# Three constant tiles made behind the x loop on GpSimd, and one store per column half

### Which function is being tuned?

```python
def reference(x, mem, ...):                        # x (1, 512, 1024), mem (1, 256, 1024)
    cos, sin = _rope_tables(x.shape[1], x.dtype)
    h = x
    for l in range(DEPTH):                         # DEPTH is 1
        h = h + _hybrid_mixer(_rmsnorm(h, mix_norm_g[l]), w_in[l], ..., w_out[l], cos, sin)
        h = h + _memory_cross_attention(_rmsnorm(h, mem_q_norm_g[l]), mem, mem_kv_norm_g[l],
                                        w_mq[l], w_mkv[l], w_mo[l])
        h = h + _swiglu(_rmsnorm(h, ffn_norm_g[l]), w_gate[l], w_up[l], w_down[l])
    return _rmsnorm(h, final_norm_g)
```

### What does the change do?

GpSimd makes `same_row`, `ident_bf` and `own_mask` after the last sum of the x loop (k = 7) and no longer ahead of the loop. The output tensor becomes 128 rows of 512 columns, in the layout of `out_rows`, so each column half is stored by one DMA; half 0 is issued by ScalarE from its own queue, half 1 by SyncE. The host puts the two sides together.

```diff
-            for half in (1, 0):
-                sp.wait_ge(out_made[half], 1)
-                for s in range(SIDES):
-                    c = half * 256
-                    sp.dma_start(out[:, s * HALF + c:s * HALF + c + 256],
-                                 out_rows[s * OWN:(s + 1) * OWN, c:c + 256]).then_inc(stored, 16)
-            sp.wait_ge(stored, 64)
+            sp.wait_ge(out_made[1], 1)
+            sp.dma_start(out[:, 256:], out_rows[:, 256:]).then_inc(stored, 16)
+            sp.wait_ge(stored, 32)
...
-            link(pool.memset(same_row[:, :], 0.0))
-            for base in (0, OWN, -OWN):
-                link(pool.affine_select(out=same_row[:, :], ...))
-            link(pool.memset(ident_bf[:, :], 0.0))
-            for base in (0, -OWN):
-                link(pool.affine_select(out=ident_bf[:, :], ...))
-
-            link(pool.memset(own_mask[:, :], 0.0))
-            for r in range(2):
...
-            made.then_inc(own_mask_made, 1)
-            pool.wait_ge(own_mask_made, 1)
+
+            def more_constants():
+                link(pool.memset(same_row[:, :], 0.0))
+                for base in (0, OWN, -OWN):
+                    link(pool.affine_select(out=same_row[:, :], ...))
+                link(pool.memset(ident_bf[:, :], 0.0))
+                for base in (0, -OWN):
+                    link(pool.affine_select(out=ident_bf[:, :], ...))
+
+                link(pool.memset(own_mask[:, :], 0.0))
+                for r in range(2):
...
+                made.then_inc(own_mask_made, 1)
+                pool.wait_ge(own_mask_made, 1)
...
                         pool.tensor_tensor(acc[:, :], sq[:, 0, :] if k == 1 else acc[:, :], sq[:, k % 2, :],
                                            ALU.add).then_inc(x_summed, 1)
+                    if k == KD - 1:
+                        more_constants()
...
                     act.activation(out_rows[:, 0:256], out_rows[:, 0:256], ACT.Copy, scale=st(H_RSTD + LAST)).then_inc(out_made[0], 1)
+                    act.wait_ge(out_made[0], 1)
+                    act.dma_start(out[:, 0:256], out_rows[:, 0:256]).then_inc(stored, 16)
...
-    out = nc.dram_tensor("out", (OWN, D), F32, kind="ExternalOutput").ap()
+    out = nc.dram_tensor("out", (P, HALF), F32, kind="ExternalOutput").ap()
...
-    return np.concatenate([res.results[c]["out"] for c in range(NCORES)])[None]
+    rows = [np.concatenate([res.results[c]["out"][s * OWN:(s + 1) * OWN] for s in range(SIDES)], axis=1) for c in range(NCORES)]
+    return np.concatenate(rows)[None]
```

More of the change, by code:

```diff
@@ L673, in _ @@
             pool.memset(upto[0:OWN, 0, OWN:].bitcast(F32), 0.0).then_inc(upto_made, 1)
-            link(pool.memset(same_row[:, :], 0.0))
-            for base in (0, OWN, -OWN):
-                link(pool.affine_select(out=same_row[:, :], in_=same_row[:, :], compare_op=ALU.not_equal, fill=1.0,
-                                        base=base, pattern=[[-1, P]], channel_multiplier=1))
-            link(pool.memset(ident_bf[:, :], 0.0))
-            for base in (0, -OWN):
-                link(pool.affine_select(out=ident_bf[:, :], in_=ident_bf[:, :], compare_op=ALU.not_equal, fill=1.0,
-                                        base=base, pattern=[[-1, OWN]], channel_multiplier=1))
@@ L683, in _ @@
-            link(pool.memset(own_mask[:, :], 0.0))
-            for r in range(2):
[L685 to L689, removed]
-            made.then_inc(own_mask_made, 1)
-            pool.wait_ge(own_mask_made, 1)
+            def more_constants():
+                link(pool.memset(same_row[:, :], 0.0))
+                for base in (0, OWN, -OWN):
+                    link(pool.affine_select(out=same_row[:, :], in_=same_row[:, :], compare_op=ALU.not_equal, fill=1.0,
+                                            base=base, pattern=[[-1, P]], channel_multiplier=1))
+                link(pool.memset(ident_bf[:, :], 0.0))
+                for base in (0, -OWN):
+                    link(pool.affine_select(out=ident_bf[:, :], in_=ident_bf[:, :], compare_op=ALU.not_equal, fill=1.0,
+                                            base=base, pattern=[[-1, OWN]], channel_multiplier=1))
+                link(pool.memset(own_mask[:, :], 0.0))
+                for r in range(2):
+                    rs = slice(r * OWN, (r + 1) * OWN)
+                    made = pool.affine_select(out=own_mask[rs, :], in_=own_mask[rs, :], compare_op=ALU.is_ge, fill=MASKED,
+                                              base=0, pattern=[[-1, OWN]], channel_multiplier=1)
+                    if r == 0:
+                        link(made)
+                made.then_inc(own_mask_made, 1)
+                pool.wait_ge(own_mask_made, 1)
```

### Where does the old version spend its time?

The page is one execution under the profiler, slowest core; times in us unless marked ns, Lnnn a source line. Parts: engine busy times, 40 slices in busy tenths (PEclk is TensorE's granted clock), DMA queues, the critical chain, the costliest instruction groups (busy, mean ns, idle before and its releaser), DMA issues.

```text
span 219.9 us, 4378 instructions; the slowest of 8 cores (219.4 to 219.9 us)
## 1 busy us (share of the span) xinstructions
PE 208.5 (95%) x1381; PEld 142.9 (65%) x1381; DVE 87.5 (40%) x163; ACT 77.7 (35%) x157; POOL 38.4 (17%) x61
## 2 busy tenths in 40 slices
PE   6789999999999999999999999989999999999980
PEld 2769988866877788866599677775333234466760
DVE  3649954855764743646246363212101001010101
ACT  4768545445656544227245232121030110400001
POOL 7689903500050500010102001000000000000000
PEclk9999999999999999999999999999999999999997
DMA  6899999999999999286999999999999999999101
GB/s 155 266 309 293 328 295 336 331 329 351 327 335 327 300 308 326 110 228 184 263 288 357 297 358 320 342 331 334 326 325 296 342 348 322 358 335 350 63 0 48
DMA packets 20533, 62.90 MB, mean 286 GB/s; under 512 B 2336, under 2 KB 4640, under 8 KB 20512
## 3 DMA queue, kind: packets, MB, share of 16 engines
q1 hardware_dynamic: 20336, 62.11, 87.7%
q0 software_dynamic: 176, 0.52, 0.8%
HBM read 62.36 MB, written 0.26 MB: 285 GB/s over the span
## 4 chain that ended last, share of the span: by engine, by line
PE 89%; POOL 4%; issue 2%; ACT 2%; DVE 1%; POOLq 0%; ACTq 0%; DVEq 0%
PE bank L1293 37%; PE bank L1285 13%; PE bank L1287 12%; PE bank L1286 12%; PE bank L1300 5%; PE bank L1536 2%; PE bank L1507 2%; PE bank L1595 1%; PE bank L1502 1%; POOL upto L670 1%; POOL same_row L676 1%; POOL acc L708 1%; PE bank L1307 1%; PE bank L1579 0%; PE bank L1414 0%
## 5 line engine op out<-in xcount | busy, mean ns | idle before, releaser
L1004 DVE SCALAR_TENSOR_TENSOR w_halves<-w_raw,head,w_halves 128x512 fp32r<-128x512 f32 (+2 forms) x37 | 27.3, 758 | 18.9 <-ACT w_halves L776 18.6
L776 ACT ACTIVATE w_halves<-w_raw,head 128x512 fp32r<-128x512 f32 (+2 forms) x37 | 22.8, 633 | 10.8 <-PE bank L1287 8.7
L1285 PE MATMUL bank<-w_halves,xt 128*128 128x512 f32 (+1 forms) x60 | 21.2, 354 | 2.2 <-DVE w_halves L1004 2.2
L661 POOL TENSOR_TENSOR stat<-stat,neg_half 128x1 f32<-128x1 f32 (+3 forms) x8 | 5.7, 718 | 88.6 <-DVE stat L1249 36.4
L1286 PE MATMUL bank<-w_halves,xt 128*128 128x512 f32 (+1 forms) x60 | 20.8, 347 | 0.0
L1287 PE MATMUL bank<-w_halves,xt 128*128 128x512 f32 (+1 forms) x60 | 20.8, 347 | 0.0
L1124 DVE SCALAR_TENSOR_TENSOR hidden<-bank,stat,silu 128x512 f32<-128x512 f32 (+1 forms) x3 | 2.1, 707 | 33.7 <-PE bank L1293 33.7
L1285 PEld LDWEIGHTS bank<-w_halves,xt 128*128 128x128 f32 x60 | 11.3, 189 | 4.6 <-issue 3.2
L1293 PE MATMUL bank<-w_raw,h_t 128*64 128x512 f32 (+1 forms) x64 | 14.2, 574 | 0.0
L1285 PE MATMUL bank<-xt,w_halves 128*128 128x512 f32 x32 | 12.8, 400 | 0.0
L1287 PE MATMUL bank<-xt,w_halves 128*128 128x512 f32 x32 | 12.6, 394 | 0.0
(11 more groups left out here) (291 smaller groups left out, 409.4 us busy)
## 6 DMA issues: line engine op xcount, KB each, us to landing
w_raw<-in_w SPq DMA_DIRECT2D x49, 512.0 KB, 17.1
late_x<-in_w SPq DMA_DIRECT2D x19, 512.0 KB, 11.6
w_raw<-in_w SPq DMA_DIRECT2D x10, 384.0 KB, 13.2
late_km<-in_w SPq DMA_DIRECT2D x4, 512.0 KB, 11.4
late_vm<-in_w SPq DMA_DIRECT2D x4, 512.0 KB, 13.6
x_raw<-in_xt SPq DMA_DIRECT2D x7, 256.0 KB, 6.9
first_x_raw<-in_w SPq DMA_DIRECT2D x3, 512.0 KB, 17.9
late_mem<-in_w SPq DMA_DIRECT2D x3, 512.0 KB, 11.4
```

The costliest lines, as they stand in the source:

```text
L661: return pool.tensor_tensor(dst, src, neg_half[:, 0:src.shape[1]], ALU.pow)
L776: act.activation(halves(n)[0], raw(n), ACT.Copy, scale=gains[:, g:g + 1]).then_inc(w_hi, 1)
L1004: dve.scalar_tensor_tensor(lo, raw(n), gains[:, g:g + 1], hi.bitcast(F32), ALU.mult, ALU.subtract).then_inc(w_lo, 1)
L1285: pe.matmul(dst, lhs[0], rhs[0], start=first, stop=False, skip_group_check=True)
```

### How long did it take before?

| | |
|---|---|
| time, median of 3 runs | 222.48 us (221.79 to 243.17) |
| the profiled execution's own time | 221.44 us |
| its span, slowest of 8 cores | 219.9 us (219.4 to 219.9) |
| busy: TensorE / its weight loads | 208.5 us (95%) / 142.9 us (65%) |
| busy: VectorE / ScalarE / GpSimd | 87.5 / 77.7 / 38.4 us |
| DMA | 62.90 MB, mean 286 GB/s |
| chain of waits, by engine | TensorE 89%, GpSimd 4%, issue 2%, ScalarE 2%, VectorE 1% |

### Faster or slower?

Run time went down by 1.4%.

| | before | after |
|---|---|---|
| time, median of 7 runs | 242.11 us (221.79 to 243.17) | 239.62 us (218.67 to 240.89) |
| ratio of the undisturbed runs | 1 | 0.9858, 95% interval 0.9809 to 0.9907 |
| the profiled execution's own time | 221.44 us | 219.72 us |
| its span, slowest core | 219.9 us | 218.2 us |
| its span, median of the 8 cores | 219.75 us | 217.45 us |

By the ratio the change takes 1.4% off, some 3.2 us. The median core gains less, 2.5 us (219.7 to 217.2 over such runs).

What follows compares the result with a forecast made beforehand. The prediction took TensorE to bound the kernel, on the chain of waits for 89% of the span. Gains of 0.9 us (start) and 1.5 us (end) sum to 2.4 us off about 222.1: 219.8 us, range 218.4 to 221.6.

Steps and rivals of the forecast that it cites:

- Taking the undisturbed runs before as about 222.1: Starting time of the forecast: undisturbed runs of the kernel before at about 222.1 us, less 2.4 us, giving 219.8 us.
- The end, 1.5 us: Kernel end: three store issues, 1.8 us, leave the path; about 0.3 us given back for stores carrying twice the bytes.
- two queues issue one store each at once: At the end, two simultaneous issues replace SyncE's four stores in 2.40 us, taking three issues, 1.8 us, off the path.
- The start, 0.9 us: First chunks: without the tiles GpSimd's first sum ends near 10.3 us, ScalarE doesn't wait, TensorE's 0.94 us wait goes.
- Weights land well ahead of TensorE: Weight loads: the last land 6 us ahead of TensorE, so the start's gain should pass to the end, 0.9 us.
- The way to the other side: Moved tiles run beside a full VectorE and ScalarE's first store starts slowly, eating both gains: about 223 us.

### Why was the prediction right about the change and wrong about the time?

The forecast was 219.8 us, in a range of 218.4 to 221.6, from a gain of 2.4 us: 0.9 at the start and 1.5 at the end. In the undisturbed runs the change was worth a ratio of 0.9858 (0.9809 to 0.9907), and 219.8 us is 0.990 of the 222.1 us that the forecast started from, within that interval. The median core gained 2.5 us. The median time that came out, 239.62 us, is far outside the range.

**The main cause of the gain is the stores.** With the new stores alone the ratio was 0.9914 (0.9884 to 0.9944), with the moved tiles alone 0.995 (0.9921 to 0.9979), and 0.86% and 0.5% add up to the 1.4% of both, as near as such intervals can tell. In spans of the median core it is 1.7 and 0.9 us, and 2.5 for both. The rest of the 3.2 us by the ratio lies in single late cores, which 8 of 14 undisturbed runs of the kernel before had and neither of two after; that these went with the change isn't shown.

- **"Taking the undisturbed runs before as about 222.1": the step that failed.** Such runs do lie there: 14 of 20 further runs of the kernel before had 221.5 to 223.3 us. But the time asked for is a median of all runs, and four of the seven before and five of the seven after took some 20 us more, with cores at a mean granted clock near 0.87. One of the three times given before, 243.17 us, had shown it; the range left it out. Both kernels have such runs, and the two medians, 242.11 and 239.62 us, still differ by 2.5 us; what makes a core run so was not looked into.
- **The end, 1.5 us: the size about right, the reason half wrong.** I counted three issues of 0.60 us off the path, less 0.3 for the bigger stores. From the first issue to the end of the span it was 4.2 us before and 2.4 to 2.6 after, 1.7 us less: the issues were 0.62 us apart, and the later of the two bigger stores landed 2.1 to 2.3 us after its issue against 2.0 to 2.1, so they gave back 0.2 us or less. But I had "two queues issue one store each at once" do part of it. With both stores issued by SyncE, one after the other, the ratio was 0.9863 (0.9822 to 0.9904) and the end took 2.5 to 2.7 us: the second queue is worth about 0.1 us at most. The two issues were 0.44 us apart, and two stores issued together landed later (1.9 to 2.0 and 2.1 to 2.3 us after issue) than two issued in turn (1.8 to 1.9). The gain is two stores of 128 rows in place of four of 64.
- **The start, 0.9 us: right in the main.** The three tiles ahead of the x loop held up GpSimd's first sum of squares, ScalarE stood in the wait for it, and TensorE idled near 16 us. Without them the sum was to end near 10.3 us and ended at 10.40; ScalarE's wait of 2.29 us went, and so did TensorE's gap near 16 us. TensorE's first product with `x_own` starts 1.0 us earlier (median of the cores, 32.59 to 31.57). With the tiles made twice over ahead of the loop, 4.4 us more of them, TensorE idled 3.9 to 5.3 us at that place and the undisturbed cores took 5.8 us more than with the stores alone. So it is the wait for the sum, and not the tiles running beside VectorE, that had cost TensorE time. What I hadn't counted is that the sums, now earlier, run beside VectorE's splits of weights near 11 us: on three of eight cores of the changed kernel TensorE idles 0.40 to 0.80 us near 12 us, where the kernel before has no gap.
- **"Weights land well ahead of TensorE", so the gain passes whole: wrong on some cores.** I read that from the last slabs, which land 6 us before their use. The slabs that ScalarE splits are read earlier, ahead of TensorE, and near 46 us they had no such margin once the start was earlier: ScalarE waited there for a landing on none of 16 profiled cores with the tiles ahead of the loop, and on 14 of 24 with them behind it, 0.3 to 2.2 us. On nine of the 14 it lengthened TensorE's stretch behind it by 0.2 us at most, on five by 0.4 to 1.5; the 1.5 are the slowest core of the changed kernel, and there the first store is issued at 215.77 us, no earlier than the 215.72 before. Whether an earlier load of those slabs would save it wasn't tried.
- **The way to the other side** was that the moved tiles slow a full VectorE and that ScalarE's first store starts slowly. Neither ate the gain: the moved tiles ran from 25.1 to 29.3 us, 2 us later than I had put them and where VectorE had 2.9 us of idle time; ScalarE's issue took 0.38 us against SyncE's 0.34, and its store landed 0.2 to 0.3 us after SyncE's.

### What carries over to other kernels?

Work on an idle-looking engine ahead of a loop costs time when another engine's in-order queue waits for that engine's first result; read the first iterations of the loop, not the engine's busy share, and put constants just ahead of their first reader. At the end of a kernel count the stores: fewer and taller ones helped, a second issuing queue didn't. And when a bottleneck moves earlier, look at the landing margin of every reader of the stream, above all of one that works ahead of the bottleneck engine.

### What did the runs show of the hardware?

- Four stores of 64 rows by 1 KB from SyncE were issued 0.62 us apart (215.7 to 217.6 us for four) and took 0.53 to 0.57 us each to issue, two of 128 rows by 1 KB 0.44 us apart and 0.35 to 0.38 us: the store with twice the rows had the shorter issue.
- With the tiles made twice over ahead of the loop, TensorE on core 1 was idle from 15.1 to 20.07 us. Its granted clock was 1.00 up to 18 us, then 0.50, the lower of its two levels (1.2 GHz), and came back to 1.00 between 24 and 25 us, with products running without a pause since 20.07. Products of 296 columns took 0.25 us each in that stretch against 0.14 at the full clock. The gaps of 0.6 to 1.6 us near 16 us in the kernels that make the tiles once ahead of the loop show no such fall.
- The clock also fell with TensorE at work. With the new stores alone, core 3 had this between 148 and 152 us (stretch and its length, busy us of TensorE, its weight loads, VectorE, ScalarE and GpSimd with their counts, then the granted clock, the DMA share and GB/s):

```profile
147.00:148.00 1.00, 0.72 (x8) 0.61 (x8) 0.29 (x1) 0.28 (x1) 0.00 (x0) 1.00 0.96 356
148.00:149.00 1.00, 1.00 (x8) 0.70 (x8) 0.00 (x0) 0.00 (x0) 0.00 (x0) 0.58 0.96 311
149.00:150.00 1.00, 1.00 (x8) 0.74 (x6) 0.00 (x0) 0.00 (x0) 0.00 (x0) 0.50 0.99 352
...
151.00:152.00 1.00, 1.00 (x10) 0.78 (x8) 0.42 (x1) 0.00 (x0) 0.00 (x0) 0.71 1.01 303
```

In the 3 us before, TensorE's only gaps there were of 0.29 and 0.28 us, and core 2, with the same work and the same gaps, stayed at 1.00. The fall cost core 3 1.6 us. What set it off stays open. It is the only such fall that a trace shows; whether the late cores in the runs of the kernel before had the same isn't known.

- VectorE's `xt` operation, with two inputs in SBUF, took 0.69 us in the kernel before when it had started ahead of GpSimd's one-input `affine_select` (5.17 against 5.28 us), which then took 0.74 us, against 0.29 alone. It took 1.36 and 1.65 us in the kernel after, where it started behind GpSimd's two-input sum (9.11 to 10.40 us and 11.48 to 13.00 us). In these pairs the operation that started second took longer, and it ended 0.16, 0.55 and 0.54 us after the first had:

```profile
9.59 1.36 DVE L1040 TENSOR_TENSOR xt<-x_raw,xt 128x512 fp32r<-128x512 f32 x1 [0.56 <-ACT xt L795]
...
11.89 1.65 DVE L1040 TENSOR_TENSOR xt<-x_raw,xt 128x512 fp32r<-128x512 f32 x1
```

The Trainium skill, "GPSIMD Engine Reference", section "Key points", says that GpSimd shares its SBUF interfaces with VectorE and that they contend with VectorE instructions of two SBUF inputs; the three pairs agree.
